# A decoder step on one core: the sample group's output product in column strips, two more value buffers, and another split of the key products between VectorE and GpSimd

## What was changed

- The samples' output product: the eight 128-row pieces of the sum are dealt to four groups, each with its own strip of 8 output partitions (at 0, 32, 64, 96) of the same bank, and the first half of the columns is finished before the second is begun. The partial sums of the four strips are added by the product that turns the result back, with a matrix `sel4` in place of the identity; that product now has 128 rows in.
- ScalarE copies each half as soon as it is done, now on 128 partitions. The transposes of the convolution's history are made in two parts, one ahead of the turning back and one behind the norm's sum.
- Six buffers for the values in place of four; the order is `V_BUF`. Values 6 and 7 wait for the products of values 0 and 1; before, values 4 to 7 waited for those of 0 to 3.
- Sample 7's key is multiplied on VectorE and sample 4's on GpSimd (before: 4 on VectorE, 7 on GpSimd); sample 6's sum now comes last.

```diff
-        ckv = [reg(f"ckv{i}", [P, 2, D], o) for i, o in enumerate((20704, 22752, 24800, 32576))]
+        ckv = [reg(f"ckv{i}", [P, 2, D], o) for i, o in enumerate((20704, 22752, 24800, 32576, 27888, 18656))]
+        V_BUF = (4, 5, 0, 1, 3, 2, 4, 5)
...
-        co_row = reg("co_row", [B, D], 9856)
+        co_row = reg("co_row", [P, D], 9856)
+        sel4 = reg("sel4", [P, B], 9680)
...
-        POOL_KEYS = (0, 2, 3, 5, 6, 7)
-        TA_MID = {9: [(1, 0)], 10: [(1, 1)], 11: [(4, 0)], 12: [(5, 1)], 13: [(6, 1)], 14: [(7, 1)]}
-        TA_FIRST = {8: [(0, 0)], 9: [(2, 0)], 10: [(3, 0)], 11: [(4, 1)]}
-        TA_LAST = {6: ["q0"], 7: ["q1"], 8: [(0, 1)], 9: [(2, 1)], 10: [(3, 1)], 11: [(5, 0)], 12: [(6, 0)], 13: [(7, 0)]}
+        POOL_KEYS = (0, 2, 3, 4, 5, 6)
+        TA_MID = {9: [(1, 0)], 10: [(1, 1)], 11: [(4, 0)], 12: [(5, 1)], 13: [(6, 1)], 14: [(7, 0)]}
+        TA_FIRST = {8: [(0, 0)], 9: [(2, 0)], 10: [(3, 0)], 11: [(4, 1)], 14: [(7, 1)]}
+        TA_LAST = {6: ["q0"], 7: ["q1"], 8: [(0, 1)], 9: [(2, 1)], 10: [(3, 1)], 11: [(5, 0)], 12: [(6, 0)]}
...
             pe_sample_out(pe)
             pe_sample_co(pe)
-            pe_hist(pe)
+            pe_hist(pe, 0)
             pe_sample_norm(pe)
+            pe_hist(pe, 1)
...
-        KEY_SUMS = {(9, 1): [0], (10, 0): [1], (10, 1): [2], (11, 1): [3, 4], (12, 1): [5], (13, 1): [6], (14, 1): [7]}
+        KEY_SUMS = {(9, 1): [0], (10, 0): [1], (10, 1): [2], (11, 1): [3], (12, 1): [4], (13, 1): [5], (14, 1): [7, 6]}
...
             def cache(n):
-                sp.wait_ge(*((xs_scored, n - 3) if n - 4 < B else (xs_used, n - 4 - B + 1)))
+                sp.wait_ge(xs_scored, n - 3)
                 load_cache(sp, n)
+
+            def value(b):
+                if b == 0:
+                    sp.wait_ge(xa_scored, N_ATT // 2)
+                elif b == 1:
+                    sp.wait_ge(xa_done, H)
+                    sp.wait_ge(mem_stored, 32)
+                elif b < 6:
+                    sp.wait_ge(xs_scored, b + 3)
+                else:
+                    sp.wait_ge(xs_used, b - 5)
+                load_cache(sp, B + b)
...
-            cache(8)
+            value(0)
             weights(7)
+            value(1)
+            value(2)
...
-            cache(9)
+            value(3)
             up(0)
-            cache(10)
+            value(4)
             up(1)
-            for n in range(11, 2 * B):
-                cache(n)
+            for b in range(5, B):
+                value(b)
...
             dve.sem_inc(so_dve, 1)
+            V(v.tensor_reduce(sel4[:], ident[:].rearrange("p (g r) -> p r g", g=4)[:, 0:B], AX, ALU.add))
...
-                    m = nc.tensor.matmul(TB[r:r + HB, :], xSm[:, b, t, :], ckv[b % 4][:, t, half * SEQ:(half + 1) * SEQ],
+                    m = nc.tensor.matmul(TB[r:r + HB, :], xSm[:, b, t, :], ckv[V_BUF[b]][:, t, half * SEQ:(half + 1) * SEQ],
                                          start=(b == 0), stop=(b == B - 1))
...
-            for k in range(KT):
-                for half, bank in enumerate((TA, TB)):
-                    m = nc.tensor.matmul(bank[0:B, :], oS[:, k, :], wS[k // 2][:, k % 2, half * SEQ:(half + 1) * SEQ],
-                                         start=(k == 0), stop=(k == KT - 1))
-            m.then_inc(so_pe, 1)
+            for half, bank in enumerate((TA, TB)):
+                for t in range(2):
+                    for g in range(4):
+                        m = nc.tensor.matmul(bank[32 * g:32 * g + B, :], oS[:, 2 * g + t, :],
+                                             wS[g][:, t, half * SEQ:(half + 1) * SEQ], start=(t == 0), stop=(t == 1))
+                m.then_inc(so_pe, 1)
...
-                m = nc.tensor.transpose(TA[:, k * B:(k + 1) * B], co_row[:, k * P:(k + 1) * P], ident[0:B, 0:B])
+                m = nc.tensor.matmul(TA[:, k * B:(k + 1) * B], co_row[:, k * P:(k + 1) * P], sel4[:], start=True, stop=True)
...
-            act.wait_ge(so_pe, SO_CO)
             for half, bank in enumerate((TA, TB)):
-                S(a.copy(co_row[:, half * SEQ:(half + 1) * SEQ], bank[0:B, :]))
+                act.wait_ge(so_pe, SO_CO + half)
+                S(a.copy(co_row[:, half * SEQ:(half + 1) * SEQ], bank))
```

More of the change, by code:

```diff
@@ L1774, in build @@
         co_free = [sem("co_free0"), sem("co_free1")]
-        ckv_full = [sem(f"ckv_full{i}") for i in range(4)]
+        ckv_full = [sem(f"ckv_full{i}") for i in range(6)]
         def sp_stream(sp, stage, start=0):
@@ L1974, in build @@
         SUMS = {2: 0, 4: 1, 6: 2, 7: 3}
-        POOL_KEYS = (0, 2, 3, 5, 6, 7)
-        TA_MID = {9: [(1, 0)], 10: [(1, 1)], 11: [(4, 0)], 12: [(5, 1)], 13: [(6, 1)], 14: [(7, 1)]}
-        TA_FIRST = {8: [(0, 0)], 9: [(2, 0)], 10: [(3, 0)], 11: [(4, 1)]}
-        TA_LAST = {6: ["q0"], 7: ["q1"], 8: [(0, 1)], 9: [(2, 1)], 10: [(3, 1)], 11: [(5, 0)], 12: [(6, 0)], 13: [(7, 0)]}
-        SO_TURNED, SO_CO, SO_BACK, SO_SUMS = range(1, 5)
+        POOL_KEYS = (0, 2, 3, 4, 5, 6)
+        TA_MID = {9: [(1, 0)], 10: [(1, 1)], 11: [(4, 0)], 12: [(5, 1)], 13: [(6, 1)], 14: [(7, 0)]}
+        TA_FIRST = {8: [(0, 0)], 9: [(2, 0)], 10: [(3, 0)], 11: [(4, 1)], 14: [(7, 1)]}
+        TA_LAST = {6: ["q0"], 7: ["q1"], 8: [(0, 1)], 9: [(2, 1)], 10: [(3, 1)], 11: [(5, 0)], 12: [(6, 0)]}
+        SO_TURNED, SO_CO, _, SO_BACK, SO_SUMS = range(1, 6)
         SO_EXP, SO_VALUES, SO_ROWS, SO_RSTD, SO_HI, SO_GELU = range(1, 7)
@@ L2403, in load_cache @@
             name = "cache_mem_k" if n < B else "cache_mem_v"
-            eng.dma_start(ckv[n % 4][:], A[name][0, n % B].rearrange("(t p) h d -> p t (h d)", p=P)).then_inc(
-                ckv_full[n % 4], 16)
+            i = n % 4 if n < B else V_BUF[n - B]
+            eng.dma_start(ckv[i][:], A[name][0, n % B].rearrange("(t p) h d -> p t (h d)", p=P)).then_inc(ckv_full[i], 16)
         def act_cache(act):
@@ L2531, in pe_sample_v @@
                 pe.wait_ge(rq_ready, H)
-            pe.wait_ge(ckv_full[b % 4], 16 * (B // 4 + b // 4 + 1))
+            pe.wait_ge(ckv_full[V_BUF[b]], 16 * (B // 4 + 1 if V_BUF[b] < 4 else b // 6 + 1))
             for half in range(2):
@@ L2608, in vec_sample_co, with pe_hist @@
             v.tensor_tensor(alo[:, :, SEQ:T], hS[:], ahi[:, :, SEQ:T].bitcast(F32), ALU.subtract).then_inc(so_dve, 1)
-        def pe_hist(pe):
+        def pe_hist(pe, i):
             pe.wait_ge(hist_in, 16)
             pe.wait_ge(rstd_ready, 3)
[L2615 to L2620, removed]
+            bank = pe_bank(pe, 2 + i)
+            for f in range(NFT):
+                m = nc.tensor.transpose(bank[:, f * 2 * B:(f + 1) * 2 * B],
+                                        hist_rows[:, (i * NFT + f) * P:(i * NFT + f + 1) * P], ident[0:2 * B, 0:2 * B])
+            m.then_inc(bank_full[2 + i], 1)
         def taps(j):
```

## The computation

```python
def finish_layer(x, y_m, y_a, mem_k, mem_v, conv_hist, lp):
    ...
    h = rms_norm(x, lp['norm_cross'])
    q = rms_norm((h @ lp['w_cq']).reshape(B, T, H_C, DH_C), lp['cq_norm'])
    s = jnp.einsum('bthd,bmhd->bhtm', q, mem_k.astype(q.dtype)).astype(jnp.float32) * (DH_C ** -0.5)
    p = jax.nn.softmax(s, axis=-1).astype(x.dtype)
    o = jnp.einsum('bhtm,bmhd->bthd', p, mem_v.astype(x.dtype)).reshape(B, T, D_MODEL)
    x = x + o @ lp['w_co']
    h = rms_norm(x, lp['norm_ffn'])
    u = h @ lp['w_up']
    u_ext = jnp.concatenate([conv_hist.astype(u.dtype), u], axis=1)
    ...
```

## The kernel as it stood

| what | before |
|---|---|
| median of 3 runs | 1170.56 us (1167.3 to 1171.91) |
| the profiled execution's own time | 1174.57 us |
| its span | 1172.8 us |
| mean granted TensorE clock | 0.947 |
| TensorE matmuls busy | 1053.1 us (90%) |
| VectorE, ScalarE, GpSimd busy | 582.4, 490.0, 403.6 us |
| shares of the chain that ended last | PE 61%, DVE 18%, issue 10%, ACT 5%, DMA 3%, POOL 2% |

### Profiler output for the unedited kernel

The page is one execution under the profiler, slowest core; times in us unless marked ns, Lnnn a source line. Parts: engine busy times, 40 slices in busy tenths (PEclk is TensorE's granted clock), DMA queues, the critical chain, the costliest instruction groups (busy, mean ns, idle before and its releaser), DMA issues.

```text
span 1172.8 us, 19742 instructions
## 1 busy us (share of the span) xinstructions
PE 1053.1 (90%) x7760; PEld 934.4 (80%) x7760; DVE 582.4 (50%) x1056; ACT 490.0 (42%) x964; POOL 403.6 (34%) x201
## 2 busy tenths in 40 slices
PE   3998988999799787897899998899999999999997
PEld 3977877899544676796898774189999999998996
DVE  3389999995867776433214546123333344310000
ACT  5343566543555334223344433035555555523212
POOL 3322322222312367232221554024444444443441
PEclk9998999998777889899999998789999999999999
DMA  5323322322322467354111294413333333322322
GB/s 146 91 64 85 100 64 63 101 55 73 108 58 58 162 188 226 93 179 163 52 57 37 88 358 160 131 36 90 89 90 90 92 94 95 91 84 74 98 83 89
DMA packets 165330, 121.80 MB, mean 104 GB/s; under 512 B 7383, under 2 KB 154421, under 8 KB 164974
## 3 DMA queue, kind: packets, MB, share of 16 engines
q1 hardware_dynamic: 149536, 96.35, 27.3%
q10 hardware_dynamic: 12848, 14.08, 3.6%
q0 software_dynamic: 2880, 10.49, 3.1%
HBM read 111.81 MB, written 9.27 MB: 103 GB/s over the span
## 4 chain that ended last, share of the span: by engine, by line
PE 61%; DVE 18%; issue 10%; ACT 5%; DMA 3%; POOL 2%; ACTq 1%; DVEq 0%; POOLq 0%
PE PS L247 43%; PE PS L2096 3%; DVE tk L681 3%; DVE tiny L680 2%; PE PS L2571 1%; PE PS L2042 1%; POOL wlo L1802 1%; PE PS L1034 1%; PE PS L2025 1%; DMA raw<-in_w_cv 1%; PE PS L1365 1%; DMA ckv<-in_cache_mem_v 1%; PE PS L2536 1%; PE PS L1355 1%; PE PS L1367 1%
## 5 line engine op out<-in xcount | busy, mean ns | idle before, releaser
L1802 POOL TENSOR_TENSOR wlo<-raw,whi 128x1024 fp32r<-128x1024 f32 x84 | 200.9, 2393 | 393.3 <-ACT whi L953 393.3
L247 PE MATMUL PS<-ahi,whi 128*128 128x260 f32 (+1 forms) x1408 | 298.1, 293 | 5.6 <-POOL wlo L1802 3.6
L247 PE MATMUL PS<-ahi,wlo 128*128 128x260 f32 (+1 forms) x1408 | 286.5, 285 | 0.0
L247 PE MATMUL PS<-alo,whi 128*128 128x260 f32 (+1 forms) x1408 | 285.9, 285 | 0.0
L953 ACT CAST whi<-raw 128x1024 fp32r<-128x1024 f32 x108 | 113.1, 1048 | 304.1 <-PE PS L247 256.0
L247 PEld LDWEIGHTS PS<-ahi,whi 128*128 128x128 f32 (+1 forms) x1408 | 221.3, 191 | 13.3 <-issue 11.1
L247 PEld LDWEIGHTS PS<-alo,whi 128*128 128x128 f32 (+1 forms) x1408 | 219.7, 191 | 0.0
L247 PEld LDWEIGHTS PS<-ahi,wlo 128*128 128x128 f32 (+1 forms) x1408 | 219.5, 190 | 0.0
L2950 POOL TENSOR_TENSOR wlo<-raw,whi 128x1024 fp32r<-128x1024 f32 (+1 forms) x31 | 74.9, 2416 | 206.4 <-ACT whi L2988 206.4
L2696 DVE SCALAR_TENSOR_TENSOR PS<-ub,cw,PS 128x512 f32<-128x512 f32 x44 | 33.2, 755 | 157.3 <-ACT PS L2674 157.3
L247 PE MATMUL PS<-gHi,whi 128*128 128x260 f32 x352 | 71.1, 283 | 0.0
(11 more groups left out here) (536 smaller groups left out, 1786.8 us busy)
## 6 DMA issues: line engine op xcount, KB each, us to landing
raw<-in_w_up SPq DMA_DIRECT2D x44, 512.0 KB, 3.8
raw<-in_w_in SPq DMA_DIRECT2D x30, 512.0 KB, 3.8
ckv<-in_cache_mem_v SPq DMA_DIRECT2D x8, 1024.0 KB, 5.5
raw<-in_w_down SPq DMA_DIRECT2D x16, 448.0 KB, 3.6
raw<-in_w_ck SPq DMA_DIRECT2D x8, 512.0 KB, 4.3
raw<-in_w_cv SPq DMA_DIRECT2D x8, 512.0 KB, 4.3
raw<-in_w_out SPq DMA_DIRECT2D x8, 512.0 KB, 4.2
ckv<-in_cache_mem_k ACTq DMA_DIRECT2D x4, 1024.0 KB, 8.3
```

Of the source, the lines that this page charges most:

```text
L247: ins = nc.tensor.matmul(out[0:m, half, 0:HALF], w[:, s, k, 0:m], x[:, k0 + k, half * HALF:(half + 1) * HALF], start=(first and k == 0 and ...
L1802: nc.gpsimd.tensor_tensor(wlo[:, s], raw[:, s], whi[:, s].bitcast(F32), ALU.subtract).then_inc(split_full[s], 1)
```

## Timing with the edit

The edit saved 1.3% of the run time.

The changed kernel takes 1156.63 us (median of 4 runs, 1154.63 to 1157.27) against 1171.24 us before (median of 4, 1167.3 to 1174.74): a ratio of 0.9871, 95% interval 0.9845 to 0.9896, or 14.6 us less.

What follows compares the result with a forecast made beforehand. One serial chain, from the last sample's key to the up-projection TensorE waits for, was taken to bound the kernel where the change acts. 9.8 + 3.8 + 1.0 - 1.3 = 13.3 us less, so 1157 us, range 1151 to 1163.

Steps and rivals of the forecast that it cites:

- The strips overlap: Output product: its 32 matmuls take 7.0 us in strips at the lower clock, not 16.75 us; 9.8 us less.
- The turning back of the result: After the output product: 16 passes take 3.5 us, not 0.86; half of 2.86 us history transposes leaves; 1.3 us lost.
- With six buffers TensorE sets the pace of the values: Value products: the last loads arrive before their turn, so the products end at 737.2 us, not 741.0; 3.8 us less.
- The keys bring 1 us: Key products: GpSimd's last multiply, 4.61 us, leaves the path, VectorE and TensorE get more work; 1 us less.
- The way to a slower end: Output product: strips of 8 columns don't overlap, 28 us, 11 more than now; 1178 us; slower by over 0.5%: 0.03.

## Afterwards

### Why the prediction was right in sum, and which steps were not

Forecast were 1157 us and measured 1156.6. The main cause is the output product of the samples, 32 matmuls with 8 result rows each that stood alone on the serial chain: put into four strips of output partitions, they shrank from 16.75 to 5.32 us. With that part of the change alone the kernel took 1159.2 us against 1170.8, 11.6 us less. One after the other a matmul begins every 0.43 us at full clock, whether it has 8 result rows or 128 (four sums of squares, L2079, with 128 rows take 1.72 us), so it is the strips that made the product short. The value buffers alone took off 5.5 us (1165.3 us) and the key exchange alone nothing (1172.8 us, ratio 1.001, interval 0.9994 to 1.0025). The three medians add up to 11.6 + 5.5 - 2.0 = 15.1 us, against the 14.6 us of the whole: within the spread of the runs, the parts just add.

- *"The strips overlap, 9.8 us less."* The mechanism held, the size was low. It assumed half clock throughout, 7.0 us; the clock rose on the way (mean 0.68), and it took 5.32. In a run with one load moved ahead in its queue, in which the clock was full throughout the product, the same 32 matmuls take 3.62 us. One after the other, at 0.43 us each, 32 would take some 13.8 us at full clock (an estimate): four strips are worth a factor of 3.8. The Trainium skill's page "TensorE: Matmul & The Clock Gate", in the section "Part 3: Packing small matmuls — row/col tiling", says that matmuls in different 32-wide tiles of the array run at the same time; the traces agree, with four records that begin within 0.04 us of each other, and show it for results of only 8 rows.
- *"The turning back of the result (16 matmuls in place of 8 transposes) and the history's transposes give 1.3 us back."* Wrong: the stretch from the output product to the up-projection went from 7.2 to 6.7 us. The turning back took 1.90 us, not 3.5: the forecast priced it at the lower clock level, and the trace has 1.00 from 744.1 to 746.1 us. One half of the history's transposes (1.47 us in place of 2.86) is left ahead of it and covers ScalarE's second copy of the product.
- *"With six buffers TensorE sets the pace of the values, 3.8 us less."* Right in direction, too small: the stretch shrank from 16.8 to 11.0 us, and 5.5 us came off with the buffers alone. The forecast took 1.6 us a sample, the mean of a stretch that was granted 0.59, and let the last sample of before end at 741.0 us, where the trace has 741.4. In the kernel after, the first two samples took 3.68 us at 0.50, and then TensorE ran at nearly full clock, at which a sample takes 0.9 us (six in 5.36 us in the kernel with the buffers alone). So the loads are late again: the last was asked for when the second sample was done, at 727.36 us, and landed at 733.46, when TensorE had been idle for 1.66 us. The gain doesn't hang on the clock at the start: with four buffers the stretch took 16.8, 15.5 and 16.6 us in three traces, with six 11.0, 10.7 and 11.4. Close behind stands another limit, the prompt's norm on VectorE and ScalarE, which ended the stretch in the kernel with the buffers alone.
- *"The keys bring 1 us."* This step failed. VectorE and TensorE were counted, ScalarE was not. The exchange took the last key product off GpSimd and gave it to VectorE. The last score did come 2.5 us earlier, counted from GpSimd's first key product (63.5 us behind it, not 66.1). But the softmax needs ScalarE, which runs its list in order and first has to split a weight tile of the up-projection. The load of that tile stands in its queue behind the load of a value, and that waits for the seventh score: it was asked for at 711.2 us and landed at 717.6, and ScalarE sat idle for 3.0 us. Before, the same load was asked for at 708.7 us and ScalarE was held by VectorE until 718.2, so the wait lay hidden. With the load of that one tile moved ahead of the value's the wait was gone and the exponential came 2.8 us earlier, counted from the sum of key 7; the kernel took 1151.1 us, 5.5 less, and in the traces most of the rest is a higher clock elsewhere. What the exchange brings by itself once that load is out of the way was not measured.
- *The way to a slower end, strips of 8 rows that don't overlap and take 28 us,* did not come about: 32 records with a mean of 0.83 us filled 5.3 us.

The lines that show where the keys' gain went are of the changed kernel, SP's queue and ScalarE in order of time: the value's load, right behind it the weight tile's, and ScalarE's split with 2.99 us of idle time that the load ended. Below them stand the same load and split before, where VectorE ended ScalarE's wait and the split followed without one. The seventh score comes 61.2 us behind GpSimd's first key product, since two of the eight sums are now made at the end; before it came after 56.9 us, and the load with it.

```profile
710.84 0.37 SPq L2408 DMA_DIRECT2D ckv<-in_cache_mem_v  x1
711.25 0.47 SPq L2452 DMA_DIRECT2D raw<-in_w_up  x1
...
717.64 1.04 ACT L953 CAST whi<-raw 128x1024 fp32r<-128x1024 f32 x1 [2.99 <-DMA raw<-in_w_up]
```

```profile
708.71 0.47 SPq L2437 DMA_DIRECT2D raw<-in_w_up  x1
...
718.17 0.63 ACT L2236 ACTIVATE sq<-xT 128x512 f32<-128x512 f32 x1 [6.35 <-DVE xT L2354]
718.71 1.03 ACT L953 CAST whi<-raw 128x1024 fp32r<-128x1024 f32 x1
```

So the time came out within half a microsecond by luck. The gain was 14.6 us where 13.3 were forecast, and errors cancelled in it: the strips with what hangs on them were 3 us better than thought (11.6 against 9.8 - 1.3) and the values 1.7 us better, the keys some 2 us worse (by the interval from 0.7 us won to 2.9 lost, in place of 1 won); the rest is spread between runs. Of the 1.3 us that the gain was off, 0.7 are hidden by the time before, which had a median of 1170.56 us at the forecast and 1171.24 with one run more.

### What to carry to other kernels

A product with few result rows that stands alone on a serial chain is best dealt to strips of output partitions, with the adding of the strips folded into a product that has to be made anyway: 11.6 of 14.6 us came from that. When work is moved so that a result comes earlier, follow each engine's own list up to the next use of the result, the queue of transfers too: here a weight tile asked for behind a value's wait held ScalarE, and moving one line was worth 2.8 us by the trace, more than the 1 us that the key exchange had been meant to bring. Price short matmuls on such a chain at both clock levels: which one holds changed from run to run here, with the same code.

### What the runs showed of the hardware

- The clock mostly fell in or right behind stretches with little TensorE work and came back only some microseconds into the next. In the kernel with the value buffers alone it was 1.00 over the value products, 0.75 in the 3.9 us behind them and 0.57 in the first 5.7 us of the output product. The Trainium skill tells of something near in "TensorE: Matmul & The Clock Gate", section "HAM oscillation — how this bites in real kernels": waits for transfers between bursts of matmuls let the engine start slow each time. The wait here was for ScalarE and VectorE, and the trace agrees. It isn't always so: in the run with one load moved, 2.7 us with TensorE busy for 0.65 us were granted 1.00, and so was the output product behind them.
- The same code met either level. The first four samples' value products took 6.30 us in the kernel before, at 0.59, and 3.69 us with the strips alone, at 1.00, though the code of the two up to there is the same (start us, us, what, with the strips alone):

```profile
723.98 3.69 PE PS L2539 x32
```

- The up-projection began at the lower level in the kernel after as well, although the 6.6 us before it, full of small matmuls, had been granted 0.91. The stretches of that kernel:

```profile
749.30:754.90 5.60, 5.56 (x25) 5.57 (x26) 2.72 (x7) 1.28 (x1) 0.00 (x0) 0.50 0.00 0
754.90:761.00 6.10, 6.10 (x53) 6.10 (x52) 0.54 (x1) 2.42 (x4) 1.91 (x1) 0.99 0.01 3
```

  25 matmuls in 5.6 us and then 53 in 6.1: about 2.8 us lost, and before the change it was the same (0.50 from 768.5 to 774.0 us).
- In the kernel after, a 512 KB weight tile asked for 0.4 us behind a 1 MB value took 6.4 us to land; the median of the up-projection's tiles in the whole kernel is 3.8 us.
